# New issue slots for the attention heads, the GLA and the S5 step of one stage; two S5 copies moved to ScalarE, four subtractions a layer to GpSimd

## The edit

More units of stage_c have their low part made by GpSimd: of 15 to 44 rather than 15 to 26 those divisible by 3, which adds units 33, 36, 39 and 42 (27 and 30 are native). The slots of the GLA and of the attention heads move earlier, the last slot of the heads from unit 56 to 52. The two last output copies of the S5 step (four copies each, out(2) and out(3)) move from VectorE to ScalarE at the same slots, units 27 and 28. TensorE makes the last quarter of the S5 kernel after the second half's inputs, and VectorE reads that kernel after turn(0). A product of that step uses another scratch tile, and one wait of the heads on VectorE's own earlier work is left out.

```diff
             x.pool = x.split and (STAGES[x.stage][0] is stage_b and u < 44 and x.i % 4 == 3
-                                  or STAGES[x.stage][0] is stage_c and 15 <= u < 27 and u % 3 == 0)
+                                  or STAGES[x.stage][0] is stage_c and 15 <= u < 45 and u % 3 == 0)
 C_TICKS = {
-    "gla": [12, 16, 17, 19, 20, 22, 23, 24, 25, 26, 27, 28],
+    "gla": [12, 16, 17, 18, 19, 21, 22, 23, 24, 25, 26, 27],
     "norms": [8, 9, 10, 11],
     "key": [25, 28],
-    "heads0": [30, 32, 34, 36, 39, 41, 44, 46, 48, 50, 53, 55],
-    "heads1": [31, 33, 35, 37, 40, 42, 45, 47, 49, 51, 54, 56],
-    "cutm": [58],
+    "heads0": [30, 31, 34, 35, 38, 40, 42, 43, 46, 48, 50, 51],
+    "heads1": [32, 33, 36, 37, 39, 41, 43, 44, 47, 49, 51, 52],
+    "cutm": [55],
@@ TensorE, s5
                 kernel_(range(8, 12))
                 yield
-                kernel_(range(12, 16))
-                yield
                 p.wait_ge(L.V("turned", l, 0), L.A("bt", l, 1, 1), L.V("u", l, 3))
                 inputs(1, range(0, 4))
                 yield
                 inputs(1, range(4, 8))
+                yield
+                kernel_(range(12, 16))
                 yield
@@ ScalarE, s5
-                yield
+                out(1, 2, L.b[0])
+                yield
+                out(1, 3, L.b[0])
                 yield
                 yield
                 tanh(0)
@@ VectorE, heads
-                    p.wait_ge(ev_scalar("pe", l, 0, 4 + 2 * l), L.V.now())
+                    p.wait_ge(ev_scalar("pe", l, 0, 4 + 2 * l))
@@ VectorE, s5
-                    own = v2(trig_flat[96:128, :], 16)
+                    own = v2(scr[96:128, 4, :], 16)
@@
-                def out(r):
-                    p.wait_ge(L.P("y5", l, 1))
-                    for j in range(4):
-                        dst = SU[32 * r:32 * r + 32, :, :].rearrange("p c (k j) -> p c k j", j=4)[:, :, :, j]
-                        ins = e.tensor_copy(dst, v2(L.b[0][32 * j:32 * j + 32, 256 * (r % 2):256 * (r % 2) + 256], 4))
-                    ins.then_inc(V.inc("y5", l, r), 1)
-
                 def gelu(cp):
-                    p.wait_ge(L.A("y5", l, 0), V("y5", l, 3))
+                    p.wait_ge(L.A("y5", l, 0), L.A("y5", l, 1))
@@
                 scans(0)
                 yield
+                yield
+                turn(0)
+                yield
                 kernel_()
                 yield
-                turn(0)
-                yield
-                yield
                 back_turn(1)
@@
-                for i in range(7):
-                    yield
-                out(2)
-                yield
-                out(3)
-                yield
+                for i in range(9):
+                    yield
                 gelu(0)
```

More of the change, by code:

```diff
@@ L2352, in s5 @@
                 yield
-                kernel_()
                 yield
@@ L2356, in s5 @@
                 yield
+                kernel_()
                 yield
```

## The computation

```python
h = rms_norm_2(x, norm1_g[l])
z = h @ w_in[l]
(cq, ckv, kpe, gq, gk, gv, glr, gr, su, gates) = split_in(z)
o_a = mla_mixer(...)   # softmax attention, 8 heads
o_b = gla_mixer(...)   # gated linear attention, chunks of 64
o_c = s5_mixer(...)    # diagonal state space: scan, gelu, then a gate by w_glu
g = sigmoid(gates + gate_b[l]).reshape(B, L, 3, D)
merged = (g[:, :, 0] * (o_a @ w_br_mla[l])
          + g[:, :, 1] * (o_b @ w_br_gla[l])
          + g[:, :, 2] * (o_c @ w_br_s5[l]))
x = x + merged @ w_out[l]
```

## The kernel as it stood

| | |
|---|---|
| time, median of 3 runs | 2265.29 us (2264.96 to 2267.64) |
| profiled execution | 2264.96 us, span 2263.2 us |
| TensorE matmul busy | 2153.4 us (95%) |
| VectorE, ScalarE, GpSimd busy | 1664.1, 1409.4, 180.6 us |
| ScalarE table loads (L1075) | 119, mean 1283 ns |
| low parts by VectorE (L1636) | 610, mean 1220 ns |
| low parts by GpSimd (L2493) | 28, mean 2594 ns |

### One profiled run, no edit

One profiled execution on the slowest core, in us unless ns is written; L12 is line 12 of the kernel. 1 busy time (PEld: TensorE's weight loads), 2 busy tenths in 40 slices (PEclk: granted clock), 3 DMA queues, 4 the chain that ended last, 5 costly groups with the idle time before them and its releaser, 6 DMA issues.

```text
span 2263.2 us, 42342 instructions
## 1 busy us (share of the span) xinstructions
PE 2153.4 (95%) x17416; PEld 2062.9 (91%) x17416; DVE 1664.1 (74%) x3018; ACT 1409.4 (62%) x2206; POOL 180.6 (8%) x170
## 2 busy tenths in 40 slices
PE   2989999999999899999999999899999999999999
PEld 1978899999999788999999999799999998899999
DVE  5898778678868987786678875757788784657654
ACT  2678897456546778974665456964654656764542
POOL 0000000022100000000124100000030110000000
PEclk9999999999999999999999999999999999999999
DMA  7545556657656555466565531545655422455663
GB/s 281 197 159 185 176 168 225 204 179 240 234 190 200 157 183 180 165 224 205 167 197 161 185 113 56 159 145 179 190 187 186 158 88 91 145 158 166 187 191 125
DMA packets 110593, 395.26 MB, mean 175 GB/s; under 512 B 12320, under 2 KB 13888, under 8 KB 110272
## 3 DMA queue, kind: packets, MB, share of 16 engines
q1 hardware_dynamic: 96768, 344.09, 47.1%
q0 software_dynamic: 11904, 43.03, 5.9%
q10 hardware_dynamic: 1728, 5.43, 0.6%
HBM read 391.46 MB, written 1.05 MB: 173 GB/s over the span
## 4 chain that ended last, share of the span: by engine, by line
PE 72%; ACT 12%; DVE 11%; issue 3%; DMA 2%; SPq 0%; ACTq 0%; DVEq 0%
PE bank L553 71%; ACT scr L1086 3%; ACT WH L1086 3%; DVE WL L1636 3%; ACT L1075 3%; ACT arena L1086 2%; DVE arena L1732 2%; DMA ring<-in_w 2%; DVE arena L2405 1%; DVE scr L1928 1%; DVE scr L1715 1%; DVE scr L1915 1%; DVE small L1927 0%; PE bank L637 0%; DVE scr L2001 0%
## 5 line engine op out<-in xcount | busy, mean ns | idle before, releaser
L1086 ACT ACTIVATE WH<-ring 128x1024 fp32r<-128x1024 f32 (+1 forms) x638 | 669.0, 1052 | 685.1 <-PE bank L553 660.7
L553 PE MATMUL bank<-HTH,WH 128*128 128x256 f32 (+1 forms) x3408 | 974.4, 286 | 13.5 <-DVE HTL L1705 4.7
L553 PE MATMUL bank<-HTL,WH 128*128 128x256 f32 (+1 forms) x3408 | 959.5, 282 | 0.0
L553 PE MATMUL bank<-HTH,WL 128*128 128x256 f32 (+1 forms) x3408 | 959.3, 281 | 0.0
L1636 DVE TENSOR_TENSOR WL<-ring,WH 128x1024 fp32r<-128x1024 f32 (+2 forms) x610 | 739.0, 1220 | 167.7 <-ACT WH L1086 165.0
L553 PEld LDWEIGHTS bank<-HTH,WH 128*128 128x128 f32 (+1 forms) x3408 | 643.3, 189 | 26.0 <-issue 7.8
L553 PEld LDWEIGHTS bank<-HTL,WH 128*128 128x128 f32 (+1 forms) x3408 | 643.4, 189 | 2.6 <-issue 2.1
L553 PEld LDWEIGHTS bank<-HTH,WL 128*128 128x128 f32 (+1 forms) x3408 | 643.2, 189 | 0.1
L1075 ACT ACT_TABLE_LOAD x119 | 152.7, 1283 | 22.1 <-DMA arena<-in_crow 13.4
L553 PE MATMUL bank<-ff2h,WH 128*128 128x256 f32 x512 | 143.8, 281 | 0.0
L553 PE MATMUL bank<-ff2l,WH 128*128 128x256 f32 x512 | 143.8, 281 | 0.0
(11 more groups left out here) (333 smaller groups left out, 3593.0 us busy)
## 6 DMA issues: line engine op xcount, KB each, us to landing
ring<-in_w SPq DMA_DIRECT2D x620, 512.0 KB, 4.1
arena<-in_wada POOLq DMA_DIRECT2D x80, 512.0 KB, 4.8
ring<-in_w SPq DMA_DIRECT2D x24, 384.0 KB, 3.3
arena<-in_wada SPq DMA_DIRECT2D x8, 512.0 KB, 19.2
arena<-in_wada ACTq DMA_DIRECT2D x8, 512.0 KB, 21.8
XT<-in_xt SPq DMA_DIRECT2D x1, 1024.0 KB, 9.0
arena<-in_s POOLq DMA_DIRECT2D x4, 256.0 KB, 3.7
ring<-in_w SPq DMA_DIRECT2D x8, 128.0 KB, 2.0
```

What stands on the lines that cost most here:

```text
L553: ins = e.matmul(out, a, b, start=(start and i == 0), stop=(stop and i == len(pairs) - 1))
L1086: return e.activation(out, a, func, **kw)
```

## A guess before measuring

TensorE was taken to bound almost everywhere, ScalarE where the heads run. Net 2 + 1.5 - 1 = 2.5 us a layer, 5 us in two layers: 2265.3 - 5 = 2260.3 us, range 2249 to 2269 us.

## Measured

The kernel now needs 1.2% more time.

| | before | after |
|---|---|---|
| median | 2266.14 us | 2292.82 us (2292.65 to 2293.42) |
| ratio to before | | 1.0117, 95% interval 1.0100 to 1.0136 |
| span of the profiled execution | 2263.2 us | 2290.4 us |
| VectorE, ScalarE, GpSimd busy | 1664.1, 1409.4, 180.6 us | 1653.6, 1425.2, 201.7 us |
| ScalarE table loads | 119 | 123 |

A forecast was written before the change was run, and what follows sets the result against it.

The forecast's parts named there:

- The two named waits: TensorE's waits before the third GLA projection and the S5 gate, each layer: about 2 of 2.9 and 1.5 of 1.9 us back.
- The exponentials move into ScalarE's slack: Heads' softmax: first exponentials leave the projection's units for slots 40 and 41, second go from 50, 51 to 48, 49.
- 15 table loads for 13: ScalarE in the heads' stretch: two more table loads by the order of slots, 2 x 1.283 = 2.6 us.
- Copies and loads cost TensorE 1 us a layer: Mixer stages: ScalarE's eight added copies and extra table loads charged 1 us of TensorE's time, as ScalarE partly awaits weights.
- GpSimd's four subtractions are worth little: Heads' stretch: subtractions and moved copies relieve VectorE, but it is busy only 28.08 of 41 us, so little gain.
- The strongest way to the other side: Mixer stages: added loads and copies reach TensorE in full, nothing won back; 5.6 us a layer, 2276 us; slower 0.18.

## Afterwards

### Why the prediction was wrong

The prediction said 2260.3 us, 5 us faster, with 0.18 for slower. The kernel became slower: 2292.8 us, ratio 1.0117.

The main cause is the heads' new slots. With them alone put into the kernel before, it took 2283.2 us, 1.0066 times the time before; with them alone taken out of the change, it took 2269.9 us, 1.0010 times, and 25.3 of the 28.0 us by which the change had lengthened the two mixer stages were gone. Units 0 to 28 of these stages wander by a few us between runs of one program. From unit 29 on the change lost 21.5 us; the new slots alone, in the kernel before, lost 12.7 us there, and with the old slots in the change nothing was lost. TensorE takes its steps in fixed order between the weight units. The new slots bring it to a heads step one to three units after the step that feeds it, where ScalarE, which also splits each unit's weights, evaluates the gates and loads a table at each turn between Exp and Tanh, needs longer than TensorE needs for the work between. From slot 48 to the copies for the weighted sums at slot 51 ScalarE took 12.2 us without a gap, against 9.4 us for TensorE's three units and the transposes between; from slot 34 to the squares of slot 36 it took 11.5 us, against 10.5 us, and had begun 2.1 us late. Waits cost more than their own length: in the 4 us after the longest one, 4.3 us, the granted clock was 0.61, mostly the level of 1.2 GHz, and unit 37, which holds both, took 10.7 us in place of 4.6. Of the growth of the two stages 16.3 us are idle time of TensorE and 11.6 us are longer matmuls, at a mean granted clock of 0.96 in both stages, 0.99 and 0.97 before.

Step by step:

- **The two named waits, before the GLA projection and before the S5 gate, give back 2 of 2.9 and 1.5 of 1.9 us.** The mechanism was right, the size too small. Both waits vanished. Behind the first went its low clock too: units 43 to 50, with as many heads steps as before, took 2.8 us less although they hold a new wait of 1.7 us. Units 53 and 54, where the second stood, took 5.7 us in place of 9.4 in the first layer; 1.9 us of this is the wait, and 1.3 us are transposes that moved to earlier units.
- **The exponentials move into ScalarE's slack.** This is the step that failed, in three ways. First, only the second exponentials went there; slots 40 and 41 lie in the stretch in which ScalarE was busy 40.64 of 41 us, and 41 still belongs to the projection. Second, the slack, 13 of 29 us busy, was read as time that any work may use, but ScalarE spent it waiting for TensorE: in the kernel before, all 15.9 us of idle time between 1471 and 1500 us stood before high parts of weights, in seven gaps that each ended when TensorE had finished a unit. The first and the last of them:

```profile
1476.10 1.06 ACT L1086 ACTIVATE WH<-ring 128x1024 fp32r<-128x1024 f32 x1 [4.26 <-PE bank L553]
...
1499.07 1.06 ACT L1086 ACTIVATE WH<-ring 128x1024 fp32r<-128x1024 f32 x1 [2.37 <-PE bank L553]
```

The kernel has four WH buffers, and ScalarE fills one for unit u + 3 in its slot u, so its slot begins only when TensorE has ended unit u - 1, and it cannot run ahead. Third, a step is late by the time from its first input to its use, and the change cut that from five units to three in the softmax and from two to one between squares and sums in the norms, whose move the prediction did not price at all. New waits of 6.8 us for ScalarE's and 4.3 us for VectorE's part of the heads stand in the first mixer stage, at units that the prediction had not looked at. With the norm slots alone put back the loss from unit 29 on was 10.1 us in place of 21.5, so 11.4 us hang on the norms' slots and about 10 us, what was left, on the softmax's.
- **15 table loads for 13.** Right: 119 became 123 in the whole program. Three loads of 1.28 us are in the 12.2 us above.
- **Copies and loads cost TensorE 1 us a layer, the copies ScalarE about 3 us at worst.** They took ScalarE 0.62 us each, 5.0 us for the eight of a layer. For TensorE the 1 us was near: with the heads' slots put back and the copies still on ScalarE, units 29 to 31, where they stand, took 0.6 us longer than before in each layer. In the whole change, putting the copies back on VectorE gave 2290.7 us and 1.3 us less loss from unit 29 on, again about 0.6 us a layer, while GpSimd held up a second copy of the heads there.
- **GpSimd's four subtractions are worth little.** They were not free: with them back on VectorE the change took 2283.0 us, 10 us less, of which 7.5 us from unit 29 on. A subtraction that GpSimd had begun held up VectorE's small copy for the heads, 2.46 us in place of 0.42, in front of TensorE's longest wait. The Trainium skill, "SBUF — State Buffer", section "Who interferes with whom", says that a VectorE copy in a two-port mode and a GpSimd instruction exclude each other for a whole instruction. The traces agree with this: every copy that was held up here, 1.51 to 2.46 us long, ended 0.28 to 0.29 us after the subtraction. The cost needs the heads' slots: with these back, GpSimd kept its units, one copy a layer still took 1.51 us, TensorE did not wait for it, and the time was 1.0010 times that of before. The same holds with the norm slots alone put back, where TensorE has no wait behind this copy; so the 7.5 us here are most likely a part of the norms' 11.4 us and do not add to them; no run put both back.
- **The strongest way to the other side, 2276 us.** It had the direction, by loads and copies arriving in full, and missed the order of steps, which cost more.

What stays open: no run kept the early exponentials and gave the sums five units again, so whether the softmax could stand earlier at no cost is not settled. Moving the sums, or transposes and sums, one unit later left the mixer stages at 616.3 us, as with the norm slots alone put back (616.1 us); the wait only moved to another step.

### What to carry to other kernels

Where an engine's program order is fixed by slots, do not read an average of idle time as room. First ask what ended that idle time: here it was the very engine that was to gain. Then, for each step that moves, add up what the feeding engine must do, in order, from its slot to the delivery, and compare it with all that the waiting engine does in between; where that sum is longer, the bottleneck waits, and a later slot for one step may only put the wait at the next. A subtraction handed to GpSimd is not free if VectorE's copies are on the way to a step that the bottleneck waits for.

### What the runs showed of the hardware

The same 32x512 copy of VectorE took 0.42 us alone and 2.44 to 2.46 us where a subtraction of GpSimd (2.35 to 3.2 us) had begun 0.2 to 1.0 us before: once in the first mixer stage of the whole change, twice in that of the run with the S5 copies back on VectorE. With the heads' slots back it took 1.51 us, 1.1 us after such a beginning. Each time it ended 0.28 to 0.29 us after the subtraction. ScalarE copied a 32x256 piece from PSUM in about the time VectorE took (615 ns); from the chain of work that ended last in the whole change, at units 28 and 29:

```profile
1420.71 0.64 ACT arena L1086
1421.36 0.62 ACT arena L1086
1422.00 0.62 ACT arena L1086
1422.63 0.63 ACT arena L1086
```
